# A decoder block with attention and an S5 branch: the S5 work placed half to one head earlier

**Profile.** One profiled execution on the slowest core, in us unless ns is written; L12 is line 12 of the kernel. 1 busy time (PEld: TensorE's weight loads), 2 busy tenths in 40 slices (PEclk: granted clock), 3 DMA queues, 4 the chain that ended last, 5 costly groups with the idle time before them and its releaser, 6 DMA issues.

```text
span 267.0 us, 4213 instructions; the slowest of 8 cores (263.9 to 267.0 us)
## 1 busy us (share of the span) xinstructions
PE 258.9 (97%) x1636; PEld 148.8 (56%) x1636; DVE 120.0 (45%) x310; ACT 62.0 (23%) x131; POOL 31.2 (12%) x39
## 2 busy tenths in 40 slices
PE   7999999999999999999999999999899999999992
PEld 7954344447485655455465567788636556533330
DVE  0667999994104989889553231111212211210002
ACT  2473021226141113131182233211311011000002
POOL 7000000030101011317151001410000000000000
PEclk9999999999999999999999889999999999999999
DMA  5799999489999998878769979962999999999961
GB/s 144 228 261 276 240 307 344 119 277 303 325 322 297 271 339 251 240 205 248 251 212 327 339 250 304 330 232 56 300 311 330 347 336 348 347 299 321 317 199 39
DMA packets 22603, 72.02 MB, mean 270 GB/s; under 512 B 3096, under 2 KB 3352, under 8 KB 22584
## 3 DMA queue, kind: packets, MB, share of 16 engines
q1 hardware_dynamic: 21952, 70.94, 84.2%
q10 hardware_dynamic: 632, 0.82, 1.3%
HBM read 70.83 MB, written 0.92 MB: 269 GB/s over the span
## 4 chain that ended last, share of the span: by engine, by line
PE 91%; DMA 5%; ACT 1%; DVE 0%; issue 0%; SPq 0%
PE ps L1278 23%; PE ps L1309 21%; PE ps L1449 13%; PE ps L1253 8%; DMA xh<-x 3%; PE ps L1322 3%; PE ps L1221 3%; PE ps L1223 3%; PE ps L1222 3%; PE ps L1334 3%; PE ps L1256 3%; PE ps L1432 2%; DMA raw<-units 2%; PE ps L1287 1%; PE ps L1371 1%; PE ps L1359 1%
## 5 line engine op out<-in xcount | busy, mean ns | idle before, releaser
L1309 PE MATMUL ps<-hT,raw 128*128 128x512 f32 x128 | 56.5, 594 | 0.0
L1309 PEld LDWEIGHTS ps<-hT,raw 128*128 128x128 f32 x128 | 24.2, 190 | 30.5 <-issue 30.5
L489 POOL TENSOR_TENSOR bias<-bias,mask 128x512 f32<-128x512 f32 x8 | 13.5, 1690 | 114.3 <-DMA bias<-frow_dram 114.3
L1278 PE MATMUL ps<-raw,hT 128*64 128x256 f32 x192 | 24.0, 391 | 0.0
L1253 PE MATMUL ps<-raw,hT 128*128 128x512 f32 x48 | 21.7, 601 | 0.0
L1278 PEld LDWEIGHTS ps<-raw,hT 128*64 128x64 f32 x192 | 12.7, 138 | 8.7 <-issue 3.0
L1253 PEld LDWEIGHTS ps<-raw,hT 128*128 128x128 f32 x48 | 8.8, 190 | 12.8 <-issue 12.0
L502 POOL TENSOR_TENSOR xh_lo<-xh,xh_hi 128x512 fp32r<-128x512 f32 x8 | 12.6, 1582 | 28.4 <-ACT xh_hi L610 28.4
L1228 PE MATMUL ps<-ident 128*128 128x128 f32 x82 | 12.8, 321 | 1.8 <-POOL ident L476 1.8
L899 DVE CUSTOM_DVE_ANT_0 Pm<-ps,bias 128x512 f32<-128x512 f32 x8 | 5.5, 690 | 19.2 <-PE ps L1322 19.2
L1198 DVE SCALAR_TENSOR_TENSOR fr<-ps,x_rs 128x256 f32<-128x256 f32 x8 | 3.4, 425 | 23.8 <-PE ps L1287 23.8
(11 more groups left out here) (304 smaller groups left out, 402.2 us busy)
## 6 DMA issues: line engine op xcount, KB each, us to landing
raw<-units SPq DMA_DIRECT2D x36, 512.0 KB, 9.2
late_free<-units SPq DMA_DIRECT2D x26, 512.0 KB, 12.8
late_raw<-units SPq DMA_DIRECT2D x16, 512.0 KB, 11.8
late_lam<-units SPq DMA_DIRECT2D x8, 512.0 KB, 11.5
xh<-units SPq DMA_DIRECT2D x6, 512.0 KB, 6.6
xh<-x SPq DMA_DIRECT2D x4, 512.0 KB, 8.4
bias<-frow_dram SPq DMA_DIRECT2D x32, 64.0 KB, 4.1
late_xhi<-units SPq DMA_DIRECT2D x4, 512.0 KB, 11.4
```

Of the source, the lines that this page charges most:

```text
L489: nc.gpsimd.tensor_tensor(bias[:, h % 2, :], bias[:, h % 2, :], mask[:, :], ALU.add).then_inc(bias_masked, 1)
L1278: mm = MM(ps[OWN * e:OWN * e + OWN, group_bank(g), 0:256].rearrange("p (n v) -> p n v", v=P), rows[:, k, :], columns[:, :, e, :], start=(i ...
L1309: mm = MM(ps[:, B_K, :], raw_of(u)[:, k // 4, c], hT[:, k, :], start=(k == 0), stop=(k == KT - 1))
```

**Old kernel.**

- time, median of 3 runs: 266.39 us (266.26 to 266.62)
- the profiled execution: time: 268.79 us
- its span, slowest core (core 6): 267.0 us
- spans of the 8 cores: 263.9 to 267.0 us
- granted TensorE clock, core 3 (263.9 us) / core 6 (267.0 us): 0.998 / 0.989
- TensorE busy, core 6: 258.9 us (97%)
- VectorE / ScalarE / GpSimd busy: 120.0 (45%) / 62.0 (23%) / 31.2 us (12%)
- DMA: 72.02 MB, mean 270 GB/s
- chain that ended last: TensorE 91%, DMA 5%, ScalarE 1%

**Computes.**

```python
h = rmsnorm(x, g_mix[layer])
q, k, v, u, gate_a, gate_s = jnp.split(h @ w_in[layer], SPLITS, axis=-1)
# differential attention, 8 heads, two softmaxes each:
#   s = q k^T * scale + bias[head], causal;  w = softmax(s0) - lam * softmax(s1);  o = rmsnorm(w v)
attn = diff_attention(q, k, v, rel_bias, lam, subln_g[layer], lam_init)
# S5 branch: 32 groups of 16 channels, 64 complex states each
#   lb = exp((a_re + i a_im) * dt);  bb = ((lb - 1) / a) * b
#   s[t] = lb * s[t-1] + bb u[t];    y[t] = Re(c s[t]) + d u[t]
y = s5_ssm(u, ...)
z_val, z_gate = jnp.split(jax.nn.gelu(y) @ w_glu[layer], 2, axis=-1)
mixed = sigmoid(gate_a) * attn + sigmoid(gate_s) * z_val * sigmoid(z_gate)
x = x + mixed @ w_out[layer]
x = x + jnp.square(jax.nn.relu(rmsnorm(x, g_mlp[layer]) @ w1[layer])) @ w2[layer]
return rmsnorm(x, g_final)
```

**Patch.** The table of the frame (`E1`) is no longer built inside each step of the lambda table but behind it, by a function of its own, `grow_frame`; the lambda table signals before that. The turnings of the lambda table, the drive, the own drive and the readout stand earlier in TensorE's list, the reading of the drive stands ahead of head 1's softmax on VectorE, and the copies on ScalarE and the late loads follow. The spread of C (`cbd`) is done behind head 0's softmax, and C is kept in the place of a gate until then.

```diff
--- before.py
+++ after.py
@@ -184,11 +184,11 @@
          ("pk", "Pm", 0, 1), ("bias", "bias", 0, 1), ("xhi", "lam_T", 8192, 2), ("whi", "u_sb", 0, 2), ("zt", "hT", 0, 4)))
     raw_p = raw_p[U_LATE % RING:] + raw_p[:U_LATE % RING]
     xh_p = [xh[:, 2 * (j % 2):2 * (j % 2) + 2, 512 * (j // 2):512 * (j // 2) + 512] for j in range(4)]
-    late = (free_p + bbd_p + tmp_p + xhi_p + bbT_p + bb_p + decay_p + raw_p[0:2] + e1_p + raw_p[2:3] + lam_p + cbd_p + raw_p[3:]
+    late = (free_p + bbd_p + tmp_p + xhi_p + bbT_p + bb_p + decay_p + e1_p + raw_p[0:2] + lam_p + cbd_p + raw_p[2:]
             + qd_p + pk_p + bias_p + xh_p + whi_p + zt_p)
     LATE = len(late)
-    L_BBD, L_TMP, L_XHI, L_BBT, L_BB, L_DECAY, L_E1, L_LAM, L_CBD = 9, 10, 11, 13, 14, 15, 18, 21, 25
-    L_RAW = (16, 17, 20, 26, 27, 28, 29, 30)
+    L_BBD, L_TMP, L_XHI, L_BBT, L_BB, L_DECAY, L_E1, L_LAM, L_CBD = 9, 10, 11, 13, 14, 15, 16, 20, 24
+    L_RAW = (18, 19, 25, 26, 27, 28, 29, 30)
     L_QD, L_BIAS, L_XH, L_WHI, L_ZT = 31, 33, 34, 38, 40
 
 
@@ -199,7 +199,7 @@
     pw = sb("pw", [P, 8, 2, 2, PAIRS], offset=at["Pm"])
     b_nat = sb("b_nat", [P, 2, PAIRS, SSM_GROUP], offset=at["u_sb"] + 2048)
     bt = sb("bt", [P, 4, PAIRS, SSM_GROUP], offset=at["u_sb"] + 4096)
-    c_nat = sb("c_nat", [P, 2, PAIRS, SSM_GROUP], offset=at["u_own"])
+    c_nat = sb("c_nat", [P, 2, PAIRS, SSM_GROUP], offset=at["ga"])
     junk2 = sb("junk2", [P, 1024], offset=at["wT"] + 4096)
     em = sb("em", [P, 2, 1024], offset=at["lam_T"] + 8192)
     em2 = sb("em2", [P, 2, 1024], offset=at["wT"])
@@ -248,7 +248,7 @@
     frow_mm = sem("frow_mm"); frow_out = sem("frow_out"); frow_done = sem("frow_done")
     bias_masked = sem("bias_masked")
     u_copied = sem("u_copied"); u_zeroed = sem("u_zeroed"); tables_seeded = sem("tables_seeded"); spread_zeroed = sem("spread_zeroed")
-    bb_done = sem("bb_done"); bb_spread = sem("bb_spread"); c_spread = sem("c_spread"); lam_built = sem("lam_built")
+    bb_done = sem("bb_done"); bb_spread = sem("bb_spread"); c_spread = sem("c_spread"); lam_built = sem("lam_built"); frame_built = sem("frame_built")
     decay_set = sem("decay_set")
     bb_turned = sem("bb_turned"); uT_turned = sem("uT_turned"); bbT_copied = sem("bbT_copied"); uT_copied = sem("uT_copied")
     lam_turned = sem("lam_turned"); lam_copied = sem("lam_copied")
@@ -438,14 +438,14 @@
             if u == K_UNIT[3]:
                 load_unit(U_LATE + L_BBD)
                 load_unit(U_LATE + L_TMP)
-            if u == K_UNIT[4] + 1:
+            if u == K_UNIT[4]:
                 for n in range(L_XHI, L_BBT):
                     load_unit(U_LATE + n)
-            if u == K_UNIT[5] + 1:
+            if u == K_UNIT[5]:
                 load_unit(U_LATE + L_BBT)
-            if u == K_UNIT[6]:
+            if u == K_UNIT[5] + 2:
                 load_unit(U_LATE + L_BB)
-            if u == K_UNIT[7]:
+            if u == K_UNIT[6] + 2:
                 load_unit(U_LATE + L_DECAY)
         for n in range(L_DECAY + 1, L_RAW[2]):
             load_unit(U_LATE + n)
@@ -574,6 +574,8 @@
             g = G_GA + n
             act.wait_ge(unit_used, GROUPS[g][-1] + 1)
             half = slice(256 * (n % 2), 256 * (n % 2) + 256)
+            if n == 0:
+                act.wait_ge(c_spread, 4)
             nc.scalar.activation((ga, gs)[n // 2][:, half], ps[:, g % 2, 0:256], ACT.Tanh, scale=0.5).then_inc(drained_act, 1)
 
         def copy_k(h):
@@ -589,7 +591,7 @@
         def copy_wT(h):
             act.wait_ge(wT_ready, h + 1)
             if h == 0:
-                act.wait_ge(lam_built, 1)
+                act.wait_ge(frame_built, 1)
             nc.scalar.activation(wT[:, :, OWN * h:OWN * h + OWN], turned_w(h), COPY).then_inc(wT_copied, 1)
 
         def split_first_wT():
@@ -618,7 +620,6 @@
         def copy_u():
 
             act.wait_ge(bb_done, 2)
-            act.wait_ge(c_spread, 4)
             nc.scalar.activation(u_own[:, :], ps[0:OWN, B_SSM, :], COPY).then_inc(u_copied, 1)
             nc.scalar.activation(u_sb[OWN:P, 0, :], ps[OWN:P, B_SSM, :], COPY).then_inc(u_copied, 1)
             for w in range(1, WINDOWS):
@@ -674,8 +675,6 @@
                 if h == 0:
                     copy_bbT()
                     copy_uT()
-                if h == 1:
-                    copy_lam(1)
                 if 0 < h <= FIRST:
                     copy_wT(h - 1)
                 elif h:
@@ -684,8 +683,9 @@
                     drain_q(1)
                 elif h in (2, 4, 6):
                     drain_gate(h // 2 - 1)
-            if u == K_UNIT[0] + 2:
+            if u == K_UNIT[0] + 1:
                 copy_lam(0)
+                copy_lam(1)
             if u in (K_UNIT[3] + 1, K_UNIT[4] + 1):
                 for t in range(2):
                     split_xh(2 * ((u - K_UNIT[3]) // 3) + t)
@@ -878,10 +878,6 @@
 
 
         dve.wait_ge(spread_zeroed, 2)
-        for ri in range(2):
-            for g2 in range(2):
-                rows, c = slice(64 * g2, 64 * g2 + 64), slice(16 * g2, 16 * g2 + 16)
-                TS(cbd[rows, ri, :, c], c_nat[rows, ri, :, :], (1.0, -1.0)[ri], None, ALU.mult).then_inc(c_spread, 1)
         dve.wait_ge(bb_done, 2)
         for ri in range(2):
             for g2 in range(2):
@@ -943,21 +939,24 @@
             link(TT(w[1], t_im[:, :, known], p_im, ALU.mult))
             link(TT(w[2], t_re[:, :, known], p_im, ALU.mult))
             link(TT(w[3], t_im[:, :, known], p_re, ALU.mult))
-            if 2 * n <= OWN:
-                e = [t[:, 512:512 + PAIRS * n].rearrange("p (b q t) -> p b q t", q=4, t=n) for t in temps]
-                a_re, a_im = (pw[:, l, ri, 1, :].rearrange(by_block, b=UT).unsqueeze(3).to_broadcast([P, UT, 4, n])
-                              for ri in range(2))
-                e_re, e_im = (E1[:, ri, :, :].rearrange("p (q b) t -> p b q t", b=UT) for ri in range(2))
-                link(TT(e[0], e_re[:, :, :, 0:n], a_re, ALU.mult))
-                link(TT(e[1], e_im[:, :, :, 0:n], a_im, ALU.mult))
-                link(TT(e[2], e_re[:, :, :, 0:n], a_im, ALU.mult))
-                link(TT(e[3], e_im[:, :, :, 0:n], a_re, ALU.mult))
             square_powers(l) if 2 * n < WIN else settle()
             link(TT(t_re[:, :, new], w[0], w[1], ALU.subtract))
             link(TT(t_im[:, :, new], w[2], w[3], ALU.add))
-            if 2 * n <= OWN:
-                link(TT(e_re[:, :, :, n:2 * n], e[0], e[1], ALU.subtract))
-                link(TT(e_im[:, :, :, n:2 * n], e[2], e[3], ALU.add))
+            settle()
+
+        def grow_frame(l):
+
+            n = 1 << l
+            e = [em2[:, j // 2, 512 * (j % 2):512 * (j % 2) + PAIRS * n].rearrange("p (b q t) -> p b q t", q=4, t=n) for j in range(4)]
+            a_re, a_im = (pw[:, l, ri, 1, :].rearrange(by_block, b=UT).unsqueeze(3).to_broadcast([P, UT, 4, n]) for ri in range(2))
+            e_re, e_im = (E1[:, ri, :, :].rearrange("p (q b) t -> p b q t", b=UT) for ri in range(2))
+            link(TT(e[0], e_re[:, :, :, 0:n], a_re, ALU.mult))
+            link(TT(e[1], e_im[:, :, :, 0:n], a_im, ALU.mult))
+            link(TT(e[2], e_re[:, :, :, 0:n], a_im, ALU.mult))
+            link(TT(e[3], e_im[:, :, :, 0:n], a_re, ALU.mult))
+            settle()
+            link(TT(e_re[:, :, :, n:2 * n], e[0], e[1], ALU.subtract))
+            link(TT(e_im[:, :, :, n:2 * n], e[2], e[3], ALU.add))
             settle()
 
         dve.wait_ge(x_squared, TOK // 2)
@@ -1000,8 +999,15 @@
         link(nc.vector.tensor_copy(lam_ident[0:OWN, :], two_ident[0:OWN, :]))
         settle()
         TS(lam_ident[OWN:P, :], two_ident[OWN:P, :], nlam[OWN:P, 0:1], None, ALU.mult).then_inc(lam_ready, 1)
+        for l in range(OWN.bit_length() - 1):
+            grow_frame(l)
+        nc.vector.sem_inc(frame_built, 1)
         pre(0)
         post(0)
+        for ri in range(2):
+            for g2 in range(2):
+                rows, c = slice(64 * g2, 64 * g2 + 64), slice(16 * g2, 16 * g2 + 16)
+                TS(cbd[rows, ri, :, c], c_nat[rows, ri, :, :], (1.0, -1.0)[ri], None, ALU.mult).then_inc(c_spread, 1)
 
         t4 = [rt[:, k, :] for k in range(4)]
 
@@ -1118,10 +1124,11 @@
             TT(wT_lo[:, :, c], turned_w(h), wT_hi[:, :, c].bitcast(F32), ALU.subtract).then_inc(wT_lo_done, 1)
 
         for h in range(1, N_HEADS - 1):
+            if h == 1:
+                read_drive()
             pre(h)
             post(h)
             if h == 1:
-                read_drive()
                 sum_windows()
             elif h == 2:
                 start_state()
@@ -1472,21 +1479,21 @@
                 turn_group(G_Q + 1)
                 turn_bb()
             elif h == 1:
-                turn_lam(1)
-            elif h == 6:
+                drive()
+            elif h == 2:
+                own_drive()
+            elif h == 5:
                 readout()
             own_unit(K_UNIT[h] + 1, h_own_rows, None)
+            if h == 0:
+                turn_lam(0)
             if h == N_HEADS - 1:
```

(8 more changed lines are left out.)

**Estimate beforehand.** The prediction took TensorE's in-order work as the bound: 266.4 us plus a 4.7 us stand at the readout gave 271.1 us, perhaps a few tenths more from the first lambda turning; it forecast 271.0 us, range 268.0 to 273.5.

**After the run.** Slower: a run takes 2.4% more time than it did.

| | before | after |
|---|---|---|
| time, executions of the same chip | 266.26 to 268.32 us, median 266.5 (4) | 272.85, 273.10, 274.13 us |
| ratio | | 1.0242, 95% interval 1.0178 to 1.0306 |
| the profiled execution: time / span of the slowest core | 268.79 / 267.0 us | 272.85 / 271.0 us |
| spans of the 8 cores | 263.9 to 267.0 us | 266.5 to 271.0 us |

The change makes the kernel 2.4% slower.

What follows compares the result with a forecast made beforehand.

Steps and rivals of the forecast that it cites:

- TensorE is the path, and the heads hold no idle time to fill: From about 16 us on, TensorE's own work is 91% of the chain; earlier SSM work fills no idle time in the heads.
- The front part has room: Before the first scores: the lambda table is built some 9 us earlier, and the frame still ends before those scores.
- The few tenths allowed for the turnings: At the first lambda turning: perhaps a few tenths of a us on top of the summed 271.1 us.
- Reading the drive ahead of head 1's softmax is tight but fits: On VectorE before head 1's softmax: reading the drive there looks tight but fits; no loss was counted.
- The readout waits for the turning back, 4.7 us: In head 5, TensorE is ready at 124.4 us but VectorE's states end at 129.1 us, so it stands 4.7 us.
- The way to the other side: a rest keeps the slowest core's clock up, worth 3 us: At the readout: six operations of 1.22 us, stand 1.6 us, clock kept up, giving 265.0 us; faster had chance 0.08.

**Why the prediction was right, and where it was not.**

The main cause of the measured outcome is the new place of the readout, in which TensorE reads out the states of the S5 branch. It stands in head 5, behind the turning of head 4's weights, and there its states are not done. TensorE waited 3.7 us on four cores and 1.5 us on the other four. Behind the long wait its clock was at the lower level, 1.2 GHz, which cost these four cores 1.4 to 2.5 us more: the readout and the two gate units behind it took 1.17 and 1.95 us before, 1.96 and 2.54 to 3.65 us then. With the readout back in head 6, and the last bias load back ahead of the loads that wait for the readout, the ratio to the kernel before fell from 1.0242 to 1.0084 (1.0053 to 1.0114). With the readout alone moved into head 5 of the kernel before, TensorE waited 2.8 to 5.4 us there on every core.

- **TensorE is the path, and the heads hold no idle time to fill.** Right: its busy time was 258.0 us against 258.9 us, nothing came back, and a core that was 5.5 us late at head 6 was 5.5 us late at the value product.
- **The front part has room.** Right for the tables: the lambda table and what follows it ended at 52.7 us instead of 63.3 us, and the frame at 64.1 us, ahead of the first scores at 65.8 us. The few tenths allowed for the turnings were there: on core 2 the scores of head 1 started 0.3 us later.
- **Reading the drive ahead of head 1's softmax is tight but fits.** This step failed. On three cores the last combination of the drive ran beside GpSimd's mask, took 2.29 us instead of 1.22 us, and TensorE waited 0.7 us for head 1's weights. With the readout and the bias put back this was the only new wait left above 0.2 us, while 0.8% of the time remained; on one core the clock fell behind it, and the scores of the next head came 3.2 us late. No run put this reading back, so that it is the whole remainder is not shown.
- **The readout waits for the turning back, 4.7 us.** The mechanism was right, the term was mis-sized: the wait was 3.7 or 1.5 us. The 4.7 us held GpSimd's work at its old moment, where it slowed three of VectorE's six operations. In the changed kernel the mask started 0.3 to 5.3 us later than on the same core before, as the bias that it waits for landed later, and it slowed two operations or none. With GpSimd held back until the states were done, every core waited 1.5 to 1.6 us.
- **Nothing was counted for a slower clock behind the wait.** This term was missing: 1.4 to 2.5 us on the four cores with the long wait, 1.5 us on the slowest. With the wait filled by transposes the readout took 1.17 us and the gate units 1.95 us on every core, as before the change.
- **The way to the other side: a rest keeps the slowest core's clock up, worth 3 us.** Half of it came: on four cores all six operations took 1.22 us and the wait was 1.5 us. But no rest raised a clock; the long wait lowered it. The 3 us were the longer span of core 6 in the profile before (267.0 against 263.9 us). Its granted clock was 0.81 from about 145 to 160 us, with no wait of TensorE in the heads ahead of that, and nothing shows that a rest would save it.
- **The time.** 271.0 us was forecast with 268.0 to 273.5 us; measured were 272.85, 273.10 and 274.13 us. On the slowest core of the profile the wait was over-counted by 1.0 us, and the clock (1.5 us) and head 1 (0.7 us) were left out. The errors offset each other in part, so that the time came this close is partly luck.

The change also moved the last bias load behind five loads that wait for the readout. As it stands this costs nothing, since the readout is early. With only the readout put back, VectorE stood idle for up to 4.8 us ahead of head 7's softmax until that bias was there, TensorE waited up to 3.3 us, and the ratio stayed at 1.023. A part of a change undone alone can thus hide what it cost.

**What to carry to other kernels.**

When a consumer is moved earlier in an engine that never waits, look up the end of its operand on the other engine first; if the producer is not moved too, the difference is a first estimate of the loss. Price the wait with the slower matmuls behind it, not by its length alone, and read the operand's end on several cores, since a transfer's landing decides what runs beside it. Before undoing one part of a change as a test, list what else was ordered around that part, the load queue above all.

**What the hardware showed unexpectedly.**

A two-input VectorE operation on 128x1024 float32 took 1.22 us alone and 2.2 to 2.3 us when GpSimd's mask or split had started before it and ran on beside it; when VectorE had started first, it kept 1.22 us and GpSimd's mask was the longer one (1.92 us instead of 1.27 us on core 4 of the changed kernel). The Trainium skill, page "GPSIMD Engine Reference", section "1. Specifications", says that GpSimd shares its SBUF interfaces with VectorE and contends with VectorE instructions that have two SBUF inputs. The rows agree: holding GpSimd back left no operation of 2.29 us among the six ahead of the readout.

The granted clock fell to 0.50 behind stands (waits of TensorE) of very different length. It fell behind 3.7 us on all four cores of the changed kernel that had it, and behind 2.8 to 5.4 us on all eight cores, in two profiles, of the kernel with the readout alone moved. Behind 1.5 us it fell on none of four cores of the changed kernel and on five of eight with GpSimd held back. Behind the 0.7 us in head 1 it fell on none of three cores of the changed kernel and on one of three with the readout and the bias put back. The Trainium skill, page "TensorE: Matmul & The Clock Gate", Part 1, "What's actually happening", tells that the throttled clock is the default and that activity releases it, with the two levels 1.2 and 2.4 GHz. The rows agree as to the levels (0.50 to 0.51 and 1.00), and filling the stand with transposes kept the clock at 1.00; why some short stands bring the fall and others do not is left open by these runs.
